# Rounding fifteen projection jobs of each mixer: three rounded products in place of one float32 product

**Profile.** One profiled execution on the slowest core, in us unless ns is written; L12 is line 12 of the kernel. 1 busy time (PEld: TensorE's weight loads), 2 busy tenths in 40 slices (PEclk: granted clock), 3 DMA queues, 4 the chain that ended last, 5 costly groups with the idle time before them and its releaser, 6 DMA issues.

```text
span 2689.5 us, 45217 instructions
## 1 busy us (share of the span) xinstructions
PE 2572.9 (96%) x18906; PEld 1870.0 (70%) x18906; DVE 1369.1 (51%) x2698; ACT 786.5 (29%) x1496; POOL 141.4 (5%) x172
## 2 busy tenths in 40 slices
PE   7999989999999988999999999999999999999998
PEld 7999878999999877999766643333367884333333
DVE  7884664786784554764233414433354631344323
ACT  4341454344332353432243211111133331111110
POOL 0000820000000550000000000000000000000000
PEclk9999989999999998999899999999999999999999
DMA  9877311775776420555221499999982247999998
GB/s 374 311 278 269 147 49 64 265 299 204 291 294 232 173 79 3 219 220 188 79 95 63 188 422 427 428 427 428 428 332 79 109 169 324 427 428 427 427 428 343
DMA packets 72643, 701.54 MB, mean 261 GB/s; under 512 B 8816, under 2 KB 11504, under 8 KB 11760
## 3 DMA queue, kind: packets, MB, share of 16 engines
q1 hardware_dynamic: 72432, 698.54, 64.4%
HBM read 697.46 MB, written 1.05 MB: 260 GB/s over the span
## 4 chain that ended last, share of the span: by engine, by line
PE 83%; DMA 10%; DVE 3%; ACT 2%; issue 1%; SPq 0%; DVEq 0%; ACTq 0%
PE ps L1475 13%; DMA ring<-slabs 10%; PE ps L926 10%; PE ps L1707 9%; PE ps L1708 9%; PE ps L1706 9%; PE ps L1500 6%; PE ps L917 4%; PE ps L1515 4%; PE ps L1270 2%; PE ps L1685 1%; PE ps L908 1%; PE ps L1713 1%; PE ps L893 1%; PE ps L1148 1%
## 5 line engine op out<-in xcount | busy, mean ns | idle before, releaser
L1707 PE MATMUL ps<-arena_parts 128*128 128x256 f32 x2032 | 571.5, 281 | 0.0
L1706 PE MATMUL ps<-arena_parts 128*128 128x256 f32 x2032 | 571.0, 281 | 0.0
L1708 PE MATMUL ps<-arena_parts,ring_parts 128*128 128x256 f32 x2032 | 570.0, 280 | 0.0
L1708 PEld LDWEIGHTS ps<-arena_parts,ring_parts 128*128 128x128 f32 x2032 | 387.9, 191 | 0.0
L1706 PEld LDWEIGHTS ps<-arena_parts 128*128 128x128 f32 x2032 | 382.1, 188 | 0.2
L1707 PEld LDWEIGHTS ps<-arena_parts 128*128 128x128 f32 x2032 | 381.9, 188 | 0.2
L3488 DVE TENSOR_TENSOR ring_parts<-ring,arena_parts 128x2048 fp32r<-128x2048 f32 x140 | 319.2, 2290 | 110.7 <-ACT arena_parts L1901 110.4
L1901 ACT CAST arena_parts<-ring 128x2048 fp32r<-128x2048 f32 x140 | 265.7, 1906 | 296.8 <-DMA ring<-slabs 290.1
L926 PE MATMUL ps<-h,ring 128*128 128x256 f32 (+1 forms) x1152 | 265.9, 387 | 2.0 <-DVE h L3480 1.8
L1475 PE MATMUL ps<-ring,arena 128*64 128x512 f32 x1088 | 248.8, 600 | 19.5 <-DMA ring<-slabs 13.8
L3312 DVE TENSOR_TENSOR x<-ps,x 128x544 f32<-128x544 f32 x256 | 173.5, 719 | 163.0 <-PE ps L1515 110.7
(11 more groups left out here) (434 smaller groups left out, 2984.8 us busy)
## 6 DMA issues: line engine op xcount, KB each, us to landing
ring<-slabs SPq DMA_DIRECT2D x278, 1024.0 KB, 5.3
ring<-slabs SPq DMA_DIRECT2D x128, 2048.0 KB, 16.4
more<-slabs SPq DMA_DIRECT2D x60, 2048.0 KB, 16.3
more<-slabs SPq DMA_DIRECT2D x4, 1024.0 KB, 24.6
arena<-aside SPq DMA_DIRECT2D x2, 1024.0 KB, 13.5
h<-aside SPq DMA_DIRECT2D x2, 1024.0 KB, 7.6
x<-xT SPq DMA_DIRECT2D x1, 1024.0 KB, 5.7
outT<-x SPq DMA_DIRECT2D x4, 256.0 KB, 2.6
```

What stands on the lines that cost most here:

```text
L1706: nc.tensor.matmul(out, w_hi, v_hi, start=start, stop=False, skip_group_check=True)
L1707: nc.tensor.matmul(out, w_hi, v_lo, start=False, stop=False, skip_group_check=True)
L1708: return nc.tensor.matmul(out, w_lo, v_hi, start=False, stop=stop, skip_group_check=True)
```

**Timings so far.**

| what | value |
|---|---|
| median of 3 runs | 2692.2 us (2691.43 to 2700.76) |
| the profiled execution's own time | 2691.32 us |
| its span in the profile | 2689.5 us |
| TensorE busy | 2572.9 us (96%) |
| VectorE busy | 1369.1 us (51%) |
| ScalarE busy | 786.5 us (29%) |
| GpSimd busy | 141.4 us (5%) |
| mean granted TensorE clock | 0.982 |
| TensorE's share of the chain that ended last | 83% |

**Reference program.**

```python
def mixer(h):                                   # h: 256 x 1024
    parts = split_cols(h @ mix_w_in, IN_SIZES)  # qkv 1536, z 512, b, a, q 512, six k/v parts of 128, gates
    gdn = gated_deltanet(qkv, z, b, a, ...)     # causal conv, silu, chunked delta rule, norm, silu(z)
    nsa = native_sparse_attention(q, kc, vc, ks, vs, kw, vw, gates, ...)
    return concat(gdn, nsa) @ mix_w_out
```

**Change tried.** Fifteen of the 40 first jobs of each mixer, the twelve qkv chunks and three of the four z chunks, are computed as three rounded products (24 matmuls with rounded operands) in place of eight float32 products. For this the tokens are split once per mixer: ScalarE casts them in two halves and GpSimd subtracts. The 128 columns of weights of each such job are cast by ScalarE into one of three buffers (a cast waits until the job three back is done), and VectorE subtracts the rounded part in place in the ring. The first three casts stand behind the eviction of job 9, the fourth behind the exponential of unit 0, the others behind the exponentials of units 2 to 10, 12 and 13. The first three subtractions stand ahead of VectorE's evictions of the gates (jobs 12 and 13), the fourth at the end of its work of unit 0, the others at the end of the units of their casts.

```diff
+MIX_SPLIT = (14, 15, 16, 17, 23, 24, 26, 27, 29, 30, 31, 32, 35, 38, 39)
+MIX_CASTS = {2: (4,), 3: (5,), 4: (6,), 5: (7,), 6: (8,), 7: (9,), 8: (10,), 9: (11,), 10: (12,), 12: (13,), 13: (14,)}
-        more = sb("more", [P, 4, SLAB])
+        more, more_parts = twice("more", [P, 4, SLAB])
+        mix_h = more_parts[:, 0:2, :].rearrange("p a (k n) -> p a k n", k=KC)
+        def mix_hi(m):
+            return part(KBE + 1024 * (m % 3), KC, P)
+        def mix_half(q, m, whole):
+            _, _, sl, c0, _ = stage_jobs(stages[q])[MIX_SPLIT[m]]
+            i = nth_slab(stages[q], slab_at[q], sl)
+            return i, whole[:, place[i], :].rearrange("p (k n) -> p k n", k=KC)[:, :, c0:c0 + P]
...
 # TensorE
+                    elif st[0] == "mix" and i in MIX_SPLIT:
+                        m = MIX_SPLIT.index(i)
+                        pe.wait_ge(s["mix_h_lo"], 2 * st[1] + 2)
+                        pe.wait_ge(s["mix_w_lo"], len(MIX_SPLIT) * st[1] + m + 1)
+                        hi, (_, lo) = mix_hi(m), mix_half(q, m, ring_parts)
+                        for k in range(KC):
+                            mm = thirds(bank(b, n), hi[:, k], lo[:, k], mix_h[:, 0, k], mix_h[:, 1, k], k == 0, k == KC - 1)
...
 # ScalarE
+            def mix_cast(q, m):
+                i, half = mix_half(q, m, ring)
+                slab_here(act, i)
+                if m >= 3:
+                    act.wait_ge(s["proj_done"], job_at[q] + MIX_SPLIT[m - 3] + 1)
+                nc.scalar.copy(mix_hi(m), half).then_inc(s["mix_w_hi"], 1)
...
+                    for e in range(2):
+                        act.wait_ge(s["h_ready"], KC * st[1] + 4 * e + 4)
+                        nc.scalar.copy(mix_h[:, 0, 4 * e:4 * e + 4], h[:, 4 * e:4 * e + 4, 0:T1]).then_inc(s["mix_h_hi"], 1)
                     for i in range(14):
                         evict(i)
+                        if i == 9:
+                            for m in range(3):
+                                mix_cast(q, m)
...
                     exp(0)
+                    mix_cast(q, 3)
                     gdn_gates(q, st[1])
...
                         if n_unit + 1 < 24:
                             exp(n_unit + 1)
+                        for m in MIX_CASTS.get(n_unit, ()):
+                            mix_cast(q, m)
...
 # GpSimd
+                for e in range(2):
+                    four = slice(4 * e, 4 * e + 4)
+                    pool.wait_ge(s["mix_h_hi"], 2 * l + e + 1)
+                    nc.gpsimd.tensor_tensor(mix_h[:, 1, four], h[:, four, 0:T1], mix_h[:, 0, four].bitcast(F32), ALU.subtract)\
+                        .then_inc(s["mix_h_lo"], 1)
...
 # VectorE
+            def mix_low(q, m):
+                dve.wait_ge(s["mix_w_hi"], len(MIX_SPLIT) * stages[q][1] + m + 1)
+                nc.vector.tensor_tensor(mix_half(q, m, ring_parts)[1], mix_half(q, m, ring)[1], mix_hi(m).bitcast(F32),
+                                        ALU.subtract).then_inc(s["mix_w_lo"], 1)
...
                         for p in range(6):
+                            if p == 5:
+                                for m in range(3):
+                                    mix_low(q, m)
                             for i, (kind, idx, sl, _, eng) in enumerate(stage_jobs(st)[:14]):
...
                             for i in MIX_STEPS[n_unit]:
                                 mix_task(q, st, i)
+                            for m in (3,) if n_unit == 0 else MIX_CASTS.get(n_unit, ()):
+                                mix_low(q, m)
```

More of the change, by code:

```diff
@@ L539, in build @@
             "consts", "tables_in", "x_in", "meta_in", "pos_in", "cond_ready", "cond_rows", "cond_wide", "table_ready", "act_chain", "dve_chain",
+            "mix_h_hi", "mix_h_lo", "mix_w_hi", "mix_w_lo",
             "sq_ready", "ss_ready", "rstd_ready", "h_mul", "h_ready", "ada_sum", "w_hi", "w_lo",
@@ L2576, in _ @@
             for q, st in enumerate(stages):
-                if st[0] == "mix":
-                    for c in range(12):
-                        conv(q, st[1], c)
+                if st[0] != "mix":
+                    continue
+                l = st[1]
+                for e in range(2):
[3 more added lines that the diff above has]
+                        .then_inc(s["mix_h_lo"], 1)
+                for c in range(12):
+                    conv(q, l, c)
         @block.vector
```

**Outcome.** New time over old: 1.0084, so slower.

The changed kernel takes 2713.69 us (median of 6 runs, 2711.59 to 2717.71) against 2694.04 us for the kernel before in the same comparison: a ratio of 1.0084, 95% interval 1.0071 to 1.0097. It is slower by 0.84%, 19.7 us in the medians.

The account below looks back on a forecast made before the run. TensorE was taken to set the pace in the mixers, with losses only from order on VectorE. Mixer 0 loses 7.5 and mixer 1 loses 4, each regaining 3: 5 us slower, 2697 us, range 2683 to 2711 us.

Parts of the forecast that it names:

- Job 17: Both mixers: waits for the fourth subtraction behind zeroing and block keys, ending near 290.5 instead of 285.2 us, 5 us late.
- What a job saves: TensorE, mixers: a 256-column float32 job of 3.49 us takes 2.93 us rounded; fifteen jobs in two mixers return at most 17 us.
- The late rotary work: Mixer 0 only: three subtractions ahead on VectorE end the rotary work 3.4 us later; the scores come about 2.5 us late.
- The expected 1 us: Mixer 1: scores coming earlier take about 1 us off the 5 us lost at the job needing the fourth subtraction.
- The regain behind unit 2: Eleven later jobs per mixer could return 6 us; half was expected to return, 3 us per mixer.
- The loop on VectorE and ScalarE: Units 2 to 13: maximum, exponential, cast, subtraction, next maximum; estimated at 4.4 to 5.6 us a unit, close to the old pace.
- The sum: Whole kernel: mixer 0 loses 7.5 and regains 3, mixer 1 loses 4 and regains 3; 5 us slower, 2697 us.
- The other way that was named: Loop outlasts old units by 0.5 us in eleven units per mixer: nothing returns, 11 us added, 2714 us; slower given 0.2.

**Why the prediction was wrong.**

The forecast was 5 us slower; the kernel came out 19.7 us slower by its medians and 22.5 us by the two traces. Set against the traces, the work behind unit 2, which was to return 6 us and lost 4.5 us, accounts for 10.5 us of the error, and the job that waits for the fourth subtraction for 5.9 us; the rotary work was forecast 0.7 us too late.

- **The main cause of the slower time** is the order on VectorE ahead of one job. Job 17, the fourth of the rounded jobs, needs its weights' rounded-off rest, and VectorE subtracts it last in attention unit 0, behind the softmax maximum, a zeroing and the block keys. TensorE, which had not waited there at all, idled 5.4 us in mixer 0 and 5.9 us in mixer 1, and then ran all of the job in the one and most of it in the other at half the clock. The two units around it added 8.3 and 6.3 us of a total of 22.5 us in the traces. With that one subtraction moved to the front of the unit and nothing else changed, the ratio fell from 1.0084 to 1.0033.

- **What a job saves** was forecast as 0.56 us (3.49 to 2.93 us) and is 0.66 us (24 matmuls 0.118 us apart, 2.83 us); the forecast divided a row of 32 matmuls by 32, and that row holds the last one's full 0.28 us. Right in kind: five units in which a rounded job ran without a wait each came out 0.62 us shorter. On the Trainium skill's page "FP8 and Floating Point Precision", section "TensorE Precision Notes", true float32 takes four passes through the array; the rows come near that, with 0.436 us for a float32 product of 256 columns (3.49 us by eight) and 0.118 us for a rounded one, 3.7 to one.

- **The late rotary work**, three subtractions ahead of it on VectorE, was forecast to bring the scores of mixer 0 2.5 us late and brought them 1.8 us late. Right in kind; what was left out is the clock. TensorE waited 2.98 us ahead of these scores, the granted clock was 0.55 from 279.6 to 283.3 us, and the job behind them took 4.5 us from its start to the next scores.

- **Job 17** was forecast 5 us late in mixer 0, and about 4 in mixer 1 (the terms given for its end add up to 290.7 us, not 290.5). The wait itself was foreseen (5.4 and 5.9 us). The term that failed is the time of the job behind the wait: it was put at 2.93 us and took 5.1 us in mixer 0 and 4.3 us in mixer 1, since the granted clock fell to 0.50 there. The whole prediction had no term for the clock. That the idle time brought the fall is shown: with 5.4 us of useless matmuls put into the same wait the job began no earlier, ran at a granted clock of 1.00 and took 2.9 us, and the ratio went from 1.0084 to 1.0058, with intervals that just overlap. The Trainium skill's page "TensorE: Matmul & The Clock Gate", section "What's actually happening", knows two clocks, 1.2 GHz for an idle array and 2.4 GHz for a busy one; the stretches here show both, 0.50 and 1.00, side by side. The expected 1 us by which the scores were to come earlier in mixer 1 did not come: in the trace they came 0.4 us late.

- **The regain behind unit 2**, forecast as 3 us per mixer, was a loss of 1.8 and 2.6 us. Two steps failed. The loop on VectorE and ScalarE from softmax maximum to exponential to cast to subtraction was said to pace units 2 to 13; it paced none from 8 to 13, which returned nearly their whole saving, 3.1 us per mixer. And the places where another engine was just behind TensorE were not looked for. At unit 6 the exponential that TensorE needs had been ready 0.8 us early; VectorE computes without a gap ahead of it, so the saving of the two jobs in front became a wait, and the clock fell after it: from the scores of unit 2 to those of unit 8 3.2 and 4.3 us were added. The subtractions lengthen that wait: with only the eleven later jobs rounded, moving their casts and subtractions out of units 4 and 5 cut the loss between the scores of units 6 and 8 from 5.2 and 5.9 to 4.3 and 3.2 us. At unit 13 TensorE had already waited 1.39 us for ScalarE's squares; now it waited 2.60 us, and the eight matmuls behind took 3.75 us in place of 1.97.

- **The sum.** Thirty jobs at 0.66 us saved about 20 us. More waiting in the two mixers took 19.9 us. What is left, about 22 us, fits the lower clock. In the mixers, with the solve behind their units, the clock was at its lower level for 44 us before and 92 us after (twice one minus the granted clock, times the length of each stretch); half of the addition, 24 us, is what it costs at most, since TensorE idled for part of that time. That share is worked out, not run by itself; the filled wait shows the mechanism for one place.

- **The other way that was named** (slower, 2714 us) has the measured time, but rested on the loop outlasting the old units, which it did not in units 8 to 13; the number is luck and no evidence for it.

- **What stays open.** With the fourth subtraction at the front of its unit, 0.33% is left. Rounding only the eleven later jobs cost 0.42%, and 0.39% with their casts and subtractions out of units 4 and 5, although in the latter the units themselves lose only about 1 us per mixer. In their traces 9 to 10 us of the 16 to 20 us lost lie in the triangular solve behind the units, whose instructions did not change, at the lower clock. Why the clock returns later there than in the kernel before was not settled; the work ahead of it ends at another moment, and TensorE's 32-wide matmuls there have short waits of their own. Six runs with only the eleven jobs rounded spread over 10 us, those of the kernel before beside it over 4.7 us. This may also be why the parts measured alone (0.63% for the four early jobs, 0.42% for the eleven later ones) do not add up to the whole (0.84%). The three early subtractions were not moved by themselves.

**What to carry to other kernels.**

Where one engine never idles, cheaper work on it is worth its saving only where the engines that feed it have room: look up, at each place, how early the operand was ready, and take the smallest such margin, not the busy shares. Put preparatory work for a job ahead of whatever the same engine does that is needed later, and count the position of each such instruction in its in-order queue; here one instruction behind 4.3 us of other work cost 0.5% of the kernel. Price a wait on TensorE not by its length alone, but also with the work behind it at half the clock: here 5.4 us of wait made a job of 2.8 us take 5.1 us.

**What was not expected of the hardware.**

Waits far shorter than 5 us were followed by the lower clock. With only the eleven later jobs rounded and no cast or subtraction in units 4 and 5, after 1.83 us of idle time at unit 6 the next small matmuls took 1.81 us for eight where they had taken 1.00 us. With the fourth subtraction at the front of unit 0, job 17 ran at the full clock after a wait of 0.80 us in mixer 0, and mostly at half the clock after one of 1.55 us in mixer 1. The filled wait is the plainest case: 5.4 us of matmuls whose result is thrown away delayed the job behind them by at most 0.4 us and made it 2.3 us shorter in mixer 0 and 1.4 us in mixer 1.
